# Convolution with its gate last, one factor and shift for layer norm and modulation, first head's scores early

### What is the reference?

```
shift, scale, gate = ada_mod(c, ada_w[i, 0], ada_b[i, 0])    # scale and gate are 1 + ..., one vector of 1024 each
h = x * scale + shift
gb, gc, xv = split(h @ w_in, 3)                # w_in is 1024 x 3072
z  = gc * xv
zc = conv_w[0] * z[t-2] + conv_w[1] * z[t-1] + conv_w[2] * z[t]
f  = (gb * zc) @ w_out
x  = layer_norm(ALPHA * x + gate * f, ln_g, ln_b)
shift, scale, gate = ada_mod(c, ada_w[i, 1], ada_b[i, 1])
h  = x * scale + shift
q  = h @ w_q                                   # 8 heads, 2 x 128 wide each
s  = q . sub_keys                              # 128 scores for each half; top 16 of each, top 16 of their sums
f  = sum over the 8 x 16 chosen experts of softmax weight * gelu(h . u[idx]) * v[idx]
x  = layer_norm(ALPHA * x + gate * f, ln_g, ln_b)
```

### What was edited?

- The columns of the convolution's input weights are put in the order `gc`, `xv`, `gb` on the host. ScalarE copies only `gc`; `z` and the taps are done beside the `xv` chunks and after them; the gate multiplies straight from PSUM (`gb` x taps) beside the last eight chunks, followed by ScalarE's cast and the low part one chunk later. `gbT` is gone.
- PE's waits follow: `conv_copied`, then `conv_z`, then `conv_ready`.
- In the convolution 8 `ada_part`s stand beside the first eight chunks (12 beside sixteen before); 4 stand in the second MLP.
- Layer norm 0 and its modulation: `both_g = ln_g * scale` and `both_b = ln_b * scale + shift` are made ahead (`norm_and_modulation(0)`, three small operations, which the two later norms had already). `hf` is the scaled chunk without the shift; ScalarE adds the shift in its cast; the low part adds it in its fused operation. Afterwards VectorE adds the shift to `hf` (`hf_ready`, for PE's transposes) and makes `x2`.
- ScalarE's DMAs of `lam4`, `alibi` and `subln` wait for the first scaled chunk in place of the first `x2` chunk.
- Head 0's scores come right after its two query chunks; of the later heads each stands between the two chunks of the next head.
- GpSimd's first gather waits for `ln_done`, the fourth for `hrow_done`; the four low parts of the third query tile follow the second, third, fifth and seventh gather.

```diff
     split_lo(G_PQ + 1, c)
-split_lo(G_PQ + 2, 0)
-pool.wait_ge(hrow_done, 4)
+pool.wait_ge(ln_done, 8)
 for s in range(N_SLOTS):
+    if s == 3:
+        pool.wait_ge(hrow_done, 4)
     gather(s)
-    if s in (1, 3, 5):
-        split_lo(G_PQ + 2, (s + 1) // 2)
+    if s in (1, 2, 4, 6):
+        split_lo(G_PQ + 2, s // 2)
     elif s in LOW_BESIDE:
...
         n = 4 * x + c
-        if 4 <= n < 20:
+        if 4 <= n < 12:
             pe.wait_ge(conv_copied, n - 3)
+        elif 12 <= n < 20:
+            pe.wait_ge(conv_z, n - 11)
         elif n >= 20:
-            pe.wait_ge(conv_z, n - 19)
+            pe.wait_ge(conv_ready, n - 19)
         chunk(G_CONV + x, c, banks[c][:, 0:SEQ], h2, after(mod_split, 0) if n == 0 else None)
 for x in range(2):
     for c in range(CPT):
         if x == 0:
-            pe.wait_ge(conv_z, 4 + c + 1)
+            pe.wait_ge(conv_ready, 4 + c + 1)
         else:
...
 early = 0
+def query_chunk(c):
+    if c >= 4:
+        pe.wait_ge(pq_copied, c - 3)
+    chunk(G_PQ + c // CPT, c % CPT, banks[(2, 3, 6, 7)[c % 4]][:, 0:SEQ], pq_in, after(mod_split, 8) if c == 0 else None)
+def head_scores(y):
+    if y == 0:
+        pe.wait_ge(sk_landed, 16)
+    pe.wait_ge(pq_copied, 2 * y + 2)
+    if y >= 2:
+        pe.wait_ge(sc_copied, y - 1)
+    for t in range(2):
+        for x in range(2):
+            last = mm(banks[4 + y % 2][:, (2 * t + x) * P:(2 * t + x + 1) * P],
+                      pqT[:, y % 2, x, t * P:(t + 1) * P], skT[:, x], start=True, stop=True)
+    last.then_inc(sk_done, 1)
 for h in range(PEER_HEADS + 1):
     if h < PEER_HEADS:
-        for c in (2 * h, 2 * h + 1):
-            g = G_PQ + c // CPT
-            if c >= 4:
-                pe.wait_ge(pq_copied, c - 3)
-            chunk(g, c % CPT, banks[(2, 3, 6, 7)[c % 4]][:, 0:SEQ], pq_in, after(mod_split, 8) if c == 0 else None)
-    if h:
-        y = h - 1
-        if y == 0:
-            pe.wait_ge(sk_landed, 16)
-        pe.wait_ge(pq_copied, 2 * y + 2)
-        if y >= 2:
-            pe.wait_ge(sc_copied, y - 1)
-        for t in range(2):
-            for x in range(2):
-                last = mm(banks[4 + y % 2][:, (2 * t + x) * P:(2 * t + x + 1) * P],
-                          pqT[:, y % 2, x, t * P:(t + 1) * P], skT[:, x], start=True, stop=True)
-        last.then_inc(sk_done, 1)
+        query_chunk(2 * h)
+    if h >= 2:
+        head_scores(h - 1)
+    if h < PEER_HEADS:
+        query_chunk(2 * h + 1)
+    if h == 0:
+        head_scores(0)
     if 1 <= h < 3:
         t = h - 1
         for c in range(KC):
+            if t == 0:
+                pe.wait_ge(hf_ready, c + 1)
             if t and c % 4 == 0:
...
 for c in range(16):
-    act.wait_ge(lin_done, CPT * G_CONV + c + 1)
-    dst = gbT[:, c] if c < 8 else gcT[:, c - 8]
-    nc.scalar.copy(dst, banks[c % CPT][:, 0:SEQ]).then_inc(conv_copied, 1)
+    if c < KC:
+        act.wait_ge(lin_done, CPT * G_CONV + c + 1)
+        nc.scalar.copy(gcT[:, c], banks[c % CPT][:, 0:SEQ]).then_inc(conv_copied, 1)
     split_hi(G_CONV + c // CPT + 1, c % CPT)
-split_his(G_CONV + 5)
 for kc in range(KC):
-    if kc < CPT:
-        split_hi(G_CONV + 6, kc)
     act.wait_ge(conv_ready, kc + 1)
     nc.scalar.copy(zch[:, kc], zcT[:, kc]).then_inc(zc_hi, 1)
+    split_hi(G_CONV + 5 + kc // CPT, kc % CPT)
 split_his(G_COUT + 1)
 split_his(G_COUT + 2)
 layer_norm(0)
 act.dma_start(skT, subkeys[0]).then_inc(sk_landed, 16)
-act.wait_ge(ln_done, 1)
+act.wait_ge(mod_ready, 9)
 act.dma_start(lam4, lam_in).then_inc(lam_landed, 16)
 act.wait_ge(ada_used, 96)
 act.dma_start(alibi[:, :, :], alibi_in).then_inc(alibi_landed, 16)
 act.dma_start(subln, subln_in).then_inc(lam_landed, 16)
-hi_parts(hTh, hf, 0, SEQ, mod_ready, mod_hi, 8)
+for kc in range(KC):
+    act.wait_ge(mod_ready, 8 + kc + 1)
+    af(hTh[:, kc, 0:SEQ], hf[:, kc], ACT.Identity, bias=both_b[:, 0, kc:kc + 1]).then_inc(mod_hi, 1)
+def query_copy(c):
+    act.wait_ge(lin_done, CPT * G_PQ + c + 1)
+    nc.scalar.copy(pqT[:, c // 2 % 2, c % 2], banks[(2, 3, 6, 7)[c % 4]][:, 0:SEQ]).then_inc(pq_copied, 1)
+    if c % 2 == 0 and c < 12:
+        query_hi(c)
+def query_hi(c):
+    split_hi(G_PQ + c // CPT + 1, c % CPT)
+def copy_scores(y):
+    act.wait_ge(sk_done, y + 1)
+    nc.scalar.copy(sc[:, y], banks[4 + y % 2][:, :].rearrange("p (t s n) -> p t s n", t=2, s=2)).then_inc(
+        sc_copied, 1)
 def coefficient(s):
...
             act.wait_ge(sk_done, h - 1)
-        for x in range(2):
-            c = 2 * h + x
-            act.wait_ge(lin_done, CPT * G_PQ + c + 1)
-            nc.scalar.copy(pqT[:, h % 2, x], banks[(2, 3, 6, 7)[c % 4]][:, 0:SEQ]).then_inc(pq_copied, 1)
-            if c < 12:
-                split_hi(G_PQ + c // CPT + 1, c % CPT)
-    if h:
-        y = h - 1
-        act.wait_ge(sk_done, y + 1)
-        nc.scalar.copy(sc[:, y], banks[4 + y % 2][:, :].rearrange("p (t s n) -> p t s n", t=2, s=2)).then_inc(
-            sc_copied, 1)
+        query_copy(2 * h)
+    if h >= 2:
+        copy_scores(h - 1)
+    if h < PEER_HEADS:
+        query_copy(2 * h + 1)
+    if h == 0:
+        copy_scores(0)
+    if 2 * h + 1 < 12:
+        query_hi(2 * h + 1)
     if 1 <= h < 3:
...
     two(0, 0, False)
-    two(0, 1, True, 0 if layer else 3)
+    two(0, 1, True, 4 if layer else 3)
     with dve.Fori(1, 4) as p:
...
     dve.wait_ge(xc_done, 8)
+    for n in range(KC + 2):
+        if n < KC:
+            v.scalar_tensor_tensor(hf[:, n], xnT[:, n], both_g[:, 0, n:n + 1], rinv[:, 0, 0:SEQ], ALU.mult,
+                                   ALU.mult).then_inc(mod_ready, 1)
+        if n >= 2:
+            c = n - 2
+            dve.wait_ge(mod_hi, 8 + c + 1)
+            v.scalar_tensor_tensor(hTl[:, c, 0:SEQ], hf[:, c], both_b[:, 0, c:c + 1], hTh[:, c, 0:SEQ].bitcast(F32),
+                                   ALU.add, ALU.subtract).then_inc(mod_split, 1)
+    for c in range(KC):
+        v.tensor_scalar(hf[:, c], hf[:, c], both_b[:, 0, c:c + 1], None, ALU.add).then_inc(hf_ready, 1)
     scaled = []
-    for n in range(KC + 4):
+    for n in range(KC + 1):
         if n < KC:
-            mark(v.scalar_tensor_tensor(xnT[:, n], xnT[:, n], vcol("ln_g", 8 * i + n), rinv[:, 0, 0:SEQ], ALU.mult,
-                                        ALU.mult))
+            mark(v.scalar_tensor_tensor(xnT[:, n], xnT[:, n], vcol("ln_g", n), rinv[:, 0, 0:SEQ], ALU.mult, ALU.mult))
             scaled.append(seq[0])
-        if 1 <= n < KC + 1:
-            c = n - 1
-            dve.wait_ge(dve_seq, scaled[c])
-            v.tensor_scalar(x2[:, c], xnT[:, c], vcol("ln_b", 8 * i + c), None, ALU.add).then_inc(ln_done, 1)
-        if 2 <= n < KC + 2:
-            dve.wait_ge(ln_done, n - 1)
-            if dst is not None:
-                modulate_chunk(i + 1, dst, n - 2)
-        if n >= 4 and dst is not None:
-            modulate_lo(i + 1, dst, n - 4)
+        if n:
+            dve.wait_ge(dve_seq, scaled[n - 1])
+            v.tensor_scalar(x2[:, n - 1], xnT[:, n - 1], vcol("ln_b", n - 1), None, ALU.add).then_inc(ln_done, 1)
 def mixer_residual(i, g0):
...
         for c in range(KC):
-            last = v.tensor_scalar(hfT[:, c], xnt[:, c], both_g[:, i - 1, c:c + 1], both_b[:, i - 1, c:c + 1], ALU.mult,
+            last = v.tensor_scalar(hfT[:, c], xnt[:, c], both_g[:, i, c:c + 1], both_b[:, i, c:c + 1], ALU.mult,
                                    ALU.add)
...
 done = [0]
+def norm_and_modulation(i):
+    g, b = vcol("ln_g", 8 * i, 8), vcol("ln_b", 8 * i, 8)
+    mark(v.tensor_tensor(both_g[:, i], g, adaM[:, i + 1, 8:16], ALU.mult))
+    link(v.tensor_tensor(both_b[:, i], b, adaM[:, i + 1, 8:16], ALU.mult))
+    link(v.tensor_tensor(both_b[:, i], both_b[:, i], adaM[:, i + 1, 0:8], ALU.add))
 def lam_product():
...
 ada_part()
-for g in range(G_CONV + 1, G_CONV + 5):
-    for c in range(CPT):
-        split_lo(g, c)
-        if c:
-            ada_part()
+for n in range(8):
+    split_lo(G_CONV + 1 + n // CPT, n % CPT)
+    ada_part()
 ada_add(3)
-dve.wait_ge(conv_copied, 16)
 tap_done = {}
-for n in range(KC + 6):
-    if n < KC:
-        dve.wait_ge(lin_done, CPT * G_CONV + 16 + n + 1)
-        v.tensor_tensor(zT[:, n, 2:SEQ + 2], banks[n % CPT][:, 0:SEQ], gcT[:, n], ALU.mult).then_inc(conv_z, 1)
-        split_lo(G_CONV + 5 + n // CPT, n % CPT)
+def taps(n):
     for tap in range(3):
...
         tap_done[c] = seq[0]
-    c = n - 4
-    if 0 <= c < KC:
-        dve.wait_ge(dve_seq, tap_done[c])
-        v.tensor_tensor(zcT[:, c], zcT[:, c], gbT[:, c], ALU.mult).then_inc(conv_ready, 1)
-    c = n - 6
-    if 0 <= c < KC:
-        lo_part(zcl[:, c], zcT[:, c], zch[:, c], zc_hi, c + 1, zc_split)
+def gated_lo(c):
+    lo_part(zcl[:, c], zcT[:, c], zch[:, c], zc_hi, c + 1, zc_split)
+for n in range(KC):
+    dve.wait_ge(conv_copied, n + 1)
+    dve.wait_ge(lin_done, CPT * G_CONV + 8 + n + 1)
+    v.tensor_tensor(zT[:, n, 2:SEQ + 2], banks[n % CPT][:, 0:SEQ], gcT[:, n], ALU.mult).then_inc(conv_z, 1)
+    taps(n)
```

(17 more changed lines are left out.)

13 lines of the change are left out of this document (5 added, 8 removed).

### Where does the old version spend its time?

The page is one execution under the profiler, slowest core; times in us unless marked ns, Lnnn a source line. Parts: engine busy times, 40 slices in busy tenths (PEclk is TensorE's granted clock), DMA queues, the critical chain, the costliest instruction groups (busy, mean ns, idle before and its releaser), DMA issues.

```text
span 2408.5 us, 28216 instructions
## 1 busy us (share of the span) xinstructions
PE 2105.0 (87%) x9740; PEld 1346.8 (56%) x9740; DVE 1586.1 (66%) x3687; ACT 1131.3 (47%) x2752; POOL 640.0 (27%) x624
## 2 busy tenths in 40 slices
PE   7879999998999987887778989987998998888876
PEld 7759999777999987442223434432444442333222
DVE  5655677765778776866667466666658656676743
ACT  4354534534653434435444375544547444444443
POOL 0000011110001004644434233344323334444441
PEclk8789999999999988999999999999999999999998
DMA  6204587751569745999999999999999999999995
GB/s 228 88 1 165 176 297 262 245 193 46 175 220 360 266 149 182 397 416 419 420 420 417 414 407 409 417 420 420 410 421 374 415 381 420 420 420 420 420 421 209
DMA packets 132100, 768.22 MB, mean 319 GB/s; under 512 B 14464, under 2 KB 17280, under 8 KB 60032
## 3 DMA queue, kind: packets, MB, share of 16 engines
q0 software_dynamic: 87552, 587.24, 60.0%
q1 hardware_dynamic: 43696, 177.81, 20.7%
q10 hardware_dynamic: 720, 1.51, 0.2%
HBM read 765.45 MB, written 1.05 MB: 318 GB/s over the span
## 4 chain that ended last, share of the span: by engine, by line
PE 53%; DMA 25%; DVE 9%; ACT 9%; issue 2%; POOL 1%; SPq 0%; ACTq 0%; POOLq 0%; DVEq 0%
DMA arena<-experts,arena 24%; PE bank L888 13%; PE bank L531 9%; PE bank L533 9%; PE bank L532 9%; PE bank L922 7%; DVE arena L2136 3%; PE bank L663 1%; ACT arena L1367 1%; ACT L1362 1%; ACT arena L1366 1%; POOL arena L498 1%; ACT arena L1184 1%; PE bank L631 1%; ACT L1372 1%
## 5 line engine op out<-in xcount | busy, mean ns | idle before, releaser
L888 PE MATMUL bank<-arena 128*128 128x512 f32 x2048 | 983.5, 617 | 166.3 <-ACT arena L1367 166.2
L2136 DVE CUSTOM_DVE_ANT_0 arena<-arena 128x1024 f32<-128x1024 f32 x512 | 633.3, 1238 | 461.3 <-DMA arena<-experts,arena 460.6
L498 POOL DMA_INDIRECT arena<-experts,arena x512 | 560.4, 1094 | 845.7 <-PE bank L888 806.6
L888 PEld LDWEIGHTS bank<-arena 128*128 128x128 f32 x2048 | 373.5, 194 | 729.5 <-ACT arena L1367 378.5
L1593 DVE TENSOR_TENSOR wlo<-wring,whi 128x1024 fp32r<-128x1024 f32 x216 | 263.3, 1224 | 156.5 <-ACT whi L1110 156.4
L1110 ACT CAST whi<-wring 128x1024 fp32r<-128x1024 f32 x228 | 238.3, 1049 | 270.5 <-PE bank L533 263.0
L1362 ACT ACTIVATE arena<-arena 128x1 f32<-128x1 f32 x512 | 103.0, 201 | 505.6 <-DVE arena L2136 503.9
L484 POOL DMA_DIRECT2D arena<-ada_w x64 | 34.0, 531 | 684.1 <-DVE adaM L1640 665.9
L1367 ACT ACTIVATE arena<-tab,arena 128x128 f32<-128x128 f32 x512 | 205.5, 401 | 16.7
L531 PE MATMUL bank<-hTh,whi 128*128 128x256 f32 (+1 forms) x576 | 173.0, 300 | 19.5 <-DVE hTl L1602 16.8
L533 PE MATMUL bank<-hTh,wlo 128*128 128x256 f32 (+1 forms) x576 | 168.5, 293 | 0.0
...
## 6 DMA issues: line engine op xcount, KB each, us to landing
wring<-w_stream SPq DMA_DIRECT2D x236, 512.0 KB, 3.6
...
arena<-ada_w POOLq DMA_DIRECT2D x64, 512.0 KB, 5.5
alibi<-ada_w POOLq DMA_DIRECT2D x32, 512.0 KB, 5.5
arena<-experts,arena POOLq DMA_INDIRECT x512, 14.7
...
outT<-xT SPq DMA_DIRECT2D x2, 512.0 KB, 13.5
```

Of the source, the lines that this page charges most:

```text
L498: pool.indirect_dma_start(g_ring[:, r], None, experts[n // (2 * PEER_HEADS)], bass.IndirectOffsetOnAxis(idx[:, s // SLOTS % 2, s % SLOTS:s ...
L888: last = mm(banks[2 * t + b][:, :], diag[:, r], g_ring[:, r, D + b * TILE_N:D + (b + 1) * TILE_N], start=s % SLOTS == 0, stop=s % SLOTS == ...
L2136: v.tensor_tensor_reduce(g_ring[:, r, 0:D], g_ring[:, r, 0:D], hrow[:, t], 1.0, 0.0, ALU.mult, ALU.add, act8[:, r:r + 1]).then_inc(dot_don ...
```

### How long did it take before?

| | us |
|---|---|
| three runs | 2407.85, 2409.98, 2414.04 (median 2409.98) |
| the profiled execution, its own time | 2410.36 |
| its span | 2408.5 |
| PE busy | 2105.0 (87%) |
| DVE busy | 1586.1 (66%) |
| ACT busy | 1131.3 (47%) |
| POOL busy | 640.0 (27%) |
| DMA | 768.22 MB, mean 319 GB/s |

### Did it help?

Run time went down by 0.64%.

| | median us (runs) | ratio to before, 95% interval |
|---|---|---|
| before, in the same batch | 2413.88 (5) | |
| after | 2395.71 (5) | 0.9936 [0.9916, 0.9956] |

The change makes the kernel faster: by the ratio 15.4 us of 2410 (10.6 to 20.2), against 11.0 forecast; the two medians lie 18.2 us apart. The time lies in the forecast's range of 2388 to 2404, but the first gather stands at 930.85, earlier than the 932 that the forecast allows its own mechanism. For the part from layer norm to first gather that mechanism was wrong.

A forecast was written before the change was run, and what follows sets the result against it. Once expert rows are gathered the DMA engines set the pace, so only time before the first gather counts. Savings of 10.7 + 0.35 = 11.0 us from 2410.36 give 2399.4, on the median's scale 2399.0 us; range 2388 to 2404.

The forecast's parts named there:

- Part 1: Seam between convolution and output projection: only gate, cast and low part behind the last products; saves 10.7 us.
- Part 3: Layer norm to first gather: earlier chunks and scores, mostly eaten by GpSimd's lock-outs; saves 0.35 us, bounds 9.5 and -2.
- E: Time mark: the end of the output projection, where the mean sums start; 902.92 in the kernel before.
- S(23): Time mark: the end of convolution chunk 23; the last gate was forecast 3.2 us after it.
- Part 2: Four modulation-weight products moved into the second MLP, where VectorE has idle time: cost 0, bounds 0 and 2.2 us.
- Rival E: Second MLP: the four added parts find no weights landed, 18.4 us late there, 7.4 us slower overall; chance 0.04.
- GpSimd disturbs it: Before the selection: four 2.4 us low halves lock VectorE out, 256-wide operations included; its work ends at E + 35.0.
- rival B: Before the selection: VectorE's stream keeps GpSimd out until E + 25.9; saves 13.3 to 15.7 us, time 2395.5; chance 0.14.
- C: Before the selection: no lock-out of 256-wide operations, saving 10.7 + 9.5, time 2389.8; chance 0.18.
- The selection, costed at 9.6 us: Selection to first gather: 10.4 us now, less a 0.8 us lock-out that falls away since GpSimd is then idle.
- Part 4: Behind the first gather: TensorE's ninth query chunk idles 5.7 us, taken from existing idleness; cost 0, bounds 0 and 2.
- A: The forecast itself: seam saved, norm and scores eaten by the lock-out; 2399.0 us, reach 2396 to 2402; chance 0.52.

The follow-up runs named there:

- e1_seam: Kernel before with only the new column order, gate last, and four modulation parts in the second MLP: 2400.92 us, ratio 0.9950.
- e3_gaps: Kernel after, with each VectorE operation of the scale-and-shift loop into `x2` waiting for the previous one's end: 2403.75 us, ratio 0.9949.
- f1_after: Kernel after, unchanged, measured again: 2397.32 us, ratio 0.9931.
- f2_scoreslate: Kernel after, with head 0's scores behind four query chunks as in the kernel before: 2399.46 us, ratio 0.9944.
- f3_poolorder: Kernel after, with GpSimd's order as before, a fifth low half ahead of the first gather: 2400.87 us, ratio 0.9955.
- e4_castfirst: Kernel after, with ScalarE making the weights' high part before casting `zch`, except for the last chunk: 2394.46 us, ratio 0.9921.
- f4_best: Kernel after, with ScalarE's weight cast before the `zch` cast, and `x2` made by ScalarE ahead of the query copies: 2393.32 us, ratio 0.9924.

### Why was the prediction right or wrong?

| stretch, in the profiled executions | forecast saving | measured |
|---|---|---|
| up to the first convolution product | 0 | 0.5 |
| convolution products | 0 | 1.3 |
| Part 1, seam | 10.7 | 9.3 (10.8 in e1_seam, e3_gaps, f1_after) |
| Part 3, E to the first gather | 0.35 | 5.8 (4.4 against e1_seam) |
| from there to the end | 0 | -2.4 |
| sum | 11.0 | 14.5 |

- **What bounds the kernel: right.** The saturated part is unchanged (share 1.00, 412 GB/s), and a seam shortened by 10.8 us lowers the time by 12 us (8 to 16).
- **Part 1: right in every step.** The gates lie 2.98 us apart (2.99), the last comes 3.0 us behind S(23) (3.2), TensorE waits 1.72 us for the seventh `zcl` (1.8). The 1.5 us missing in the profiled execution are the clock. In 868 to 876 the granted clock was 0.78 and 0.79 of 2.4 GHz, and in the slow part products followed each other at 0.22 us in place of 0.12 (871.19 to 871.41), which is the level of 1.2 GHz; TensorE had just waited 1.72 us. The same wait stands in f1_after, with a granted clock of 1.00 in the same windows, and e1_seam, e3_gaps, f2_scoreslate and f3_poolorder have it too, with a seam of 24.8 us. e4_castfirst takes the wait away altogether.
- **Part 2: no cost seen.** TensorE is busy for 22.00 us of the 22 from 640 to 662 in the kernel after as in the one before. Rival E, with its 18 us, is excluded by the seam kernel's median; Part 2 by itself was not run.
- **Part 3: wrong.** Of the 5.8 us that it earned against the kernel before, 1.4 are that kernel's later scores at the lower clock, which e1_seam doesn't have. Up to GpSimd's first request it was right: the first query product is due behind the first `hTl` at E + 13.4 and comes at E + 13.7, and the early scores were not what VectorE waited for. The step that failed is "GpSimd disturbs it", with "I take this for the 256-wide operations too": it gave GpSimd the lock at each of its four requests, and VectorE 4 to 5 us between them. The size of a lock-out was right (e3_gaps). Who gets it was not: VectorE's operations follow each other with no gap, and GpSimd's request of 912.96 stood until the stream ended 4.4 us later. That is rival B, with its landmarks: selection at E + 25.6 (25.9), first locked-out operation 2.74 us in (2.75), gather at E + 39.1 (40 to 42.3), 0.9 us ahead of its range. The forecast's own sign, MAX8 at E + 26 "would be C", could not tell B from C; the TENSOR_TENSOR on 128x256 locked out in the selection does, as C has no lock-out of that width. B got a chance of 0.14 against 0.52, on the one pair of rows at 959.90. There VectorE's recorded start is ahead by 0.09 us and it is locked out. But that low half follows a gather of GpSimd by 0.02 us, and in such places a recorded start says little. In the kernel after the low half at 933.13 is just as close behind a gather, and VectorE's operation, recorded 0.42 us ahead of it, lasts until 0.29 us behind its end (timeline of DVE):

```profile
932.71 3.11 DVE L2039 TENSOR_TENSOR arena<-arena 128x256 f32<-128x256 f32 x1
```

  The kernel before has the same pair at 949.72 and 950.14, so the rows to doubt the reading were there. Why GpSimd gets in there the runs don't show: beside a gather alone the same TENSOR_TENSOR takes 0.40 to 0.45 us. The Trainium skill, SBUF — State Buffer, section Who interferes with whom, says that issue order and not the kind of operation decides who is blocked, and names casts and tensor_scalar operations among those that can take the shared ports. The traces agree that the kind does not decide: the same operation of the tail takes 0.47 us in the kernel after and 2.56 in e3_gaps. They agree on casts too: a CAST of 32 elements takes 0.18 or 2.27. By the recorded starts the order fits in e3_gaps, where each low half starts first, by 0.09 to 0.26 us, but not at 932.71; there the measurement stands against the rule, unless the recorded start is not the moment of issue.
- **The selection, costed at 9.6 us: 13.5.** The forecast had GpSimd finish before the selection. With VectorE first, the low halves are pushed into it: 0.40 to 2.22 us for the TENSOR_TENSOR and 0.18 to 2.27 for the CAST, 3.9 us in all. The 0.40 is the same operation free in e1_seam:

```profile
933.31 0.40 DVE L2011 TENSOR_TENSOR arena<-arena 128x256 f32<-128x256 f32 x1
933.75 0.18 DVE L2015 CAST arena<-arena 128x32 f32<-128x32 uint32 x1
```

- **Two edits costed with the others turned out to matter.** The early scores are worth 2.6 us of the gather (f2_scoreslate) and GpSimd's new order 2.3 (f3_poolorder), by the profiles; the medians point the same way (2.1 and 3.6 us), but their intervals overlap. The forecast had MAX8 behind the fourth low half, where neither would show.
- **Part 4: no cost, and its 5.7 us of idleness never came.** The low half for the ninth query chunk starts at 933.13, between the second and the third gather, and TensorE came to that chunk at 936.40 without a pause (timeline of PE): the first two gathers were issued at 930.85 and 932.15, and the low half was done at 935.5, before TensorE had finished the chunk before. The idleness ahead of the first expert slot fell from 7.58 us to 4.18.

```profile
936.40 0.28 PE L532 MATMUL bank<-hTh,whi 128*128 128x256 f32 x1
...
947.32 3.78 PE L889 MATMUL bank<-arena 128*128 128x512 f32 x4 [4.18 <-ACT arena L1378]
```

- **From first gather to the end: open.** The last gather was issued at 2365.89 before and at 2353.10 after (timelines of POOL), 12.8 us earlier, where the first was 17.0 earlier.

```profile
2365.89 0.94 POOL L498 DMA_INDIRECT arena<-experts,arena  x1 [1.56 <-PE bank L888]
```

```profile
2353.10 0.94 POOL L498 DMA_INDIRECT arena<-experts,arena  x1 [1.55 <-PE bank L889]
```

The stretch from the first gather to the end is 1460.6 us before and 1463.1 after, but 1466.3 in f1_after, which is the same kernel, and 1458.9 to 1465.6 in the others, with no order that follows their edits. So the 2.4 us given back are within what two executions differ by; whether a part of them is a cost of the earlier start the runs don't tell. The same holds for the 1.3 us of the convolution (70.8 to 71.1 us in most kernels, 69.8 in the kernel after and 69.9 in f4_best).

That the sum came near is partly luck, because the terms that failed are of opposite sign: MAX8 9.4 us too late, the selection 3.9 too short, and 2.4 given back. The range of 2388 to 2404 held A, B and C alike, so a time inside it speaks for none of them. The measured 2395.71 lies just below the 2396 to 2402 of A and at the 2395.5 of B, but the kernel before had a median of 2413.88 in that batch, not the 2409.98 that both are counted from.
